# A decoder layer on eight cores: weights laid out tile by tile in memory instead of in pairs of tiles

## What was changed

The host stores the stream tile by tile: a pair is two blocks of 128 partitions by 4 KB, one behind the other, in place of 128 partitions by 8 KB. A load of two tiles still moves 1 MB into the same slot with one instruction, now as 256 runs of 4 KB instead of 128 of 8 KB. A load of one tile reads one block of 512 KB; before, it read 4 KB out of every 8 KB. The two tiles of recurrence gates are stored in the same manner. The order of the loads, their waits and all arithmetic stay.

```diff
-                sp.dma_start(slot_of(slot), src[kind][i]).then_inc(stream_loaded[slot], 16)
+                sp.dma_start(slot_of(slot).rearrange("p (c w) -> p c w", w=TW),
+                             src[kind][i].rearrange("c p w -> p c w")).then_inc(stream_loaded[slot], 16)
...
-                _, c0, _ = place(kind, t)
-                sp.dma_start(at_place(kind, t), src[kind][t // CH][:, c0:c0 + TW]).then_inc(loaded(kind, t)[0], 16)
+                sp.dma_start(at_place(kind, t), src[kind][t // CH][t % CH]).then_inc(loaded(kind, t)[0], 16)
...
     def pairs(t):
-        return t.reshape(-1, CH, P, TW).transpose(0, 2, 1, 3).reshape(-1, P, CH * TW)
+        return t.reshape(-1, CH, P, TW)
...
-        "gates": np.concatenate([a["w_rgate"][0], a["w_igate"][0]], 2).transpose(1, 0, 2).reshape(1, P, CH * TW),
+        "gates": np.concatenate([a["w_rgate"][0], a["w_igate"][0]], 2).reshape(CH, KC // CH, P, 2 * P).transpose(0, 2, 1, 3).reshape(1, CH, P, TW),
```

## The program it belongs to

```python
proj = x @ w_in[l]                                   # 1024 x 7168
...                                                  # RG-LRU branch and short-conv branch
u = causal_dwconv(lru_in, lru_conv_w[l]) + lru_conv_b[l]
h = rg_lru(u, w_rgate[l], b_rgate[l], w_igate[l], b_igate[l], lru_lambda[l])
y_lru = (jax.nn.gelu(lru_gate) * h) @ w_lru_out[l]
y_sc = (sc_b * causal_dwconv(sc_c * sc_h, sc_conv_w[l])) @ w_sc_out[l]
x = layer_norm(DN_ALPHA * x + merged @ w_mix_out[l], ln1_g[l], ln1_b[l])
...                                                  # cross-attention on 256 memory tokens: w_q, w_k, w_v, w_xo
x = layer_norm(DN_ALPHA * x + att @ w_xo[l], ln2_g[l], ln2_b[l])
gate = causal_dwconv(x @ w_ffn_gate[l], ffn_conv_w[l]) + ffn_conv_b[l]
ffn = (jax.nn.gelu(gate) * (x @ w_ffn_up[l])) @ w_ffn_down[l]      # 1024 x 3072 x 1024
x = layer_norm(DN_ALPHA * x + ffn, ln3_g[l], ln3_b[l])
```

## The kernel as it stood

| | us |
|---|---|
| three runs, median (lowest to highest) | 350.68 (349.5 to 355.02) |
| the profiled execution, its own time | 350.26 |
| its span, slowest core (all cores) | 348.1 (339.8 to 348.1) |
| TensorE busy, share of the span | 296.4, 85% |
| the load queue, share of 16 DMA engines | 86.8%, 100.00 MB |
| loads of two tiles | 83 + 8, of 1024 KB |

### Profiler output for the unedited kernel

How to read it: one execution, slowest core, us unless ns; L and a number is a source line. 1 busy time by engine, 2 the same in 40 slices (tenths; PEclk the granted TensorE clock), 3 DMA queues, 4 the chain that set the end, 5 groups by cost and what they waited for, 6 DMA issues and landing times.

```text
span 348.1 us, 10560 instructions; the slowest of 8 cores (339.8 to 348.1 us)
## 1 busy us (share of the span) xinstructions
PE 296.4 (85%) x4836; PEld 243.0 (70%) x4836; DVE 145.4 (42%) x298; ACT 130.2 (37%) x239; POOL 13.0 (4%) x43
## 2 busy tenths in 40 slices
PE   7386979999798999777776497977999999999992
PEld 7275868888786988777676497977857668575550
DVE  2354446777686776831463213100524020211215
ACT  3424647668567477501062112111134130321310
POOL 0051000000000000000110000000210000000000
PEclk9997889999998999898998989897888888888886
DMA  7999999999999899991999999999999999999701
GB/s 150 286 354 303 340 328 342 328 334 332 345 336 333 282 298 276 330 336 52 301 311 337 337 330 353 331 328 330 315 281 348 324 352 332 331 344 348 281 2 30
DMA packets 15500, 103.82 MB, mean 298 GB/s; under 512 B 1760, under 2 KB 1888, under 8 KB 3552
## 3 DMA queue, kind: packets, MB, share of 16 engines
q1 hardware_dynamic: 14704, 100.00, 86.8%
q10 hardware_dynamic: 752, 3.15, 3.1%
HBM read 102.88 MB, written 0.26 MB: 296 GB/s over the span
## 4 chain that ended last, share of the span: by engine, by line
PE 79%; issue 9%; DMA 5%; SPq 3%; DVE 2%; ACT 1%; DVEq 0%
PE ps L515 39%; PE ps L726 8%; PE ps L529 7%; PE ps L708 7%; PE ps L530 7%; PE ps L531 7%; DMA ring<-in_stream 5%; PE ps L719 2%; SPq L480 1%; SPq L475 1%; PE ps L606 1%; SPq L486 1%; SPq L470 1%; PE ps L756 1%; DVE stats L1251 0%
## 5 line engine op out<-in xcount | busy, mean ns | idle before, releaser
L515 PE MATMUL ps<-act,ring 128*64 128x68 f32 x1984 | 74.9, 243 | 17.7 <-issue 17.4
L515 PEld LDWEIGHTS ps<-act,ring 128*64 128x64 f32 x1984 | 72.3, 156 | 21.5 <-issue 20.2
L515 PE MATMUL ps<-xw,ring 128*64 128x68 f32 x1536 | 49.0, 225 | 6.1 <-DMA ring<-in_stream 3.8
L515 PEld LDWEIGHTS ps<-xw,ring 128*64 128x64 f32 x1536 | 47.2, 139 | 9.6 <-DMA ring<-in_stream 4.8
L529 PE MATMUL ps<-x_hi,lw_hi 128*128 128x512 f32 x64 | 26.5, 415 | 6.5 <-DVE x_lo L1010 3.7
L530 PE MATMUL ps<-x_lo,lw_hi 128*128 128x512 f32 x64 | 25.9, 405 | 0.0
L531 PE MATMUL ps<-x_hi,lw_lo 128*128 128x512 f32 x64 | 25.8, 403 | 0.0
L708 PE MATMUL ps<-ring,act 128*64 128x512 f32 x88 | 24.2, 699 | 0.0
L1042 DVE SCALAR_TENSOR_TENSOR u<-ps,par,u 128x511 f32<-128x511 f32 (+2 forms) x24 | 18.0, 749 | 13.3 <-ACT u L865 12.7
L726 PE MATMUL ps<-ring,hf 128*64 128x256 f32 (+1 forms) x108 | 20.6, 528 | 0.0
L529 PEld LDWEIGHTS ps<-x_hi,lw_hi 128*128 128x128 f32 x64 | 13.0, 203 | 10.4 <-DVE x_lo L1010 4.6
(11 more groups left out here) (194 smaller groups left out, 437.1 us busy)
## 6 DMA issues: line engine op xcount, KB each, us to landing
ring<-in_stream SPq DMA_DIRECT2D x83, 1024.0 KB, 18.7
more<-in_stream SPq DMA_DIRECT2D x8, 1024.0 KB, 17.3
ring<-in_xt SPq DMA_DIRECT2D x3, 512.0 KB, 10.3
ring<-in_stream SPq DMA_DIRECT2D x2, 512.0 KB, 9.3
ring<-in_gates SPq DMA_DIRECT2D x2, 512.0 KB, 19.0
mem_t<-in_memt ACTq DMA_DIRECT2D x1, 1024.0 KB, 11.2
mem_n<-in_memn ACTq DMA_DIRECT2D x1, 1024.0 KB, 17.8
mask<-in_masks ACTq DMA_DIRECT2D x1, 512.5 KB, 9.2
```

Source lines behind the costliest of these rows:

```text
L515: ins = mm(o[c:c + COLS], w[:, c:c + COLS], rhs, start=first, stop=last)
```

## Timing with the edit

The kernel now needs 0.52% more time.

Slower by half a per cent: 352.14 us against 350.23 us, medians of 20 runs each; the ratio is 1.0052, with a 95% interval of 1.0027 to 1.0076, so 1 to 3 us. The profiled execution took 351.14 us, its span is 349.1 us (342.8 to 349.1 over the cores).

What follows compares the result with a forecast made beforehand. The prediction took loads to bound the kernel up to about 250 us, TensorE after; 95 MB of paired loads take 284 us at 336 GB/s either way, a difference of 0 to 3 us, giving 351 us, range 342 to 361.

Steps and rivals of the forecast that it cites:

- no change that counts: Whole kernel: 351 us, 342 to 361; chances 0.56 within 2%, 0.2 faster and 0.24 slower by over 2%.
- The engines' time goes by bytes, and the extra packets should be all but hidden: Paired loads: runs of 4 KB or less carried at about the rate of 8 KB; difference 0 to 3 us.
- Loads set the pace up to about 250 us: Before 250 us: weight arrival sets the time, DMA engines busy all the time from 60 to 100 us at 336 GB/s.
- From 250 us on a slightly other rate disappears behind TensorE.: From 250 us: TensorE is the limit, 39.51 us busy of 40, so a slightly different load rate is hidden.
- The slower side, a cost per packet: Some 230 us paced by loads: rate falls 4.5%, as 321 to 336 GB/s, about 361 us; chance 0.24 over 2% slower.
- The faster side: Start may save a microsecond; pair blocks read at a better rate give perhaps 8 us, 343 us; chance 0.2 over 2% faster.

## Looking back

### Why the prediction was right in its time and wrong in two steps

The main cause of the measured 0.5% is the number of packets, by way of the rate of the loads behind the merge of the branches. With 256 runs of 4 KB in place of 128 of 8 KB, the loads ran at 323.6 instead of 335.1 GB/s (60 to 100 us, mean of eight cores). A kernel that kept the old place of the weights and only cut the runs to 4 KB, by a gap of 256 bytes, ran at 329.1 GB/s where runs of 8 KB ran at 339.4 on the same chip; cut to 2 KB it ran at 313.8 and took 362.29 us, by the ratio 3.9% more than before. Each extra packet cost its engine 10 to 14 ns, of which 9 show in the median packet (309 ns with 8 KB, 159 with 4 KB, 84 with 2 KB). Whether that time passes in the DMA engine or in the memory was not tested. The tile-by-tile place in memory adds little, 0.018 of 0.114 us per load.

- **The time, 351 us with 342 to 361, and "no change that counts".** Right: 352.14 us, ratio 1.0052 (1.0027 to 1.0076).
- **"The engines' time goes by bytes, and the extra packets should be all but hidden"; 0 to 3 us in all.** The step is wrong. It was read from the first microseconds, where 378 GB/s stood for 14 to 16 us. That stretch is 2 us long, in the ramp at the start, and the same window gave 401 GB/s after the change; it can't show 3%. The 4 us stretch from 12 to 16 us, with 321 GB/s, shows it no better: after the change it had 367. From 60 to 100 us the loss is 3.4%, 0.11 us per load, which would be 10 us over 91 loads. It is not there all the time: from 180 to 200 us and from 240 to 280 both kernels loaded at the same rate (334.9 GB/s, and 323.6 against 324.0). From the merge to 320 us the loads lost 2.5 us. Why the cost doesn't show in those two stretches stays open.
- **Loads set the pace up to about 250 us.** Only in part. Between 120 and 140 us the DMA share was 0.94, and between 150 and 170 us the DMA engines of the kernel before stood idle for 7.3 us, because the next load may not start before the merge. What the first 42 loads lost (0.65 MB at 100 us) was made up there: at 160 us as much had arrived as before, and the merge came at the same time (164.6 against 164.7 us). The prediction did not price this pause, which the page of the kernel before shows as a dip to 52 GB/s.
- **"From 250 us on a slightly other rate disappears behind TensorE."** Wrong, and here the change loses its time: the loads are 0.84 MB (2.5 us) behind at 320 us, and the last product of the down projection ends 2.2 us later on the mean of the cores (one execution of each kernel). The step rested on one core at a granted clock of 0.81, whose TensorE was busy 39.51 of 40 us. Four cores of the same execution ran at full clock from 290 to 320 us and waited 4.2 to 5.4 us for loads in the down projection already before the change; on these four that product ends 2.9 us later after it.
- **The slower side, a cost per packet, at 361 us.** The mechanism was right. Its rate came near (3.4% against the assumed 4.5%), by luck, since the 321 GB/s that it was taken from became 367 after the change. The size in time was wrong: it took 230 us as paced by loads. When runs of 2 KB (a rate 7% lower) were used for the first 42 loads alone, the kernel became 1.4% slower, for the last 49 alone 2.8%; at the dose of the change the first half cost nothing that the traces show, but the times do not tell the halves apart: with the change in the first half alone the kernel took 1.0001 of the time before, in the second alone 0.9990, each known to 0.8%.
- **The faster side: the start may save a microsecond, the two blocks may be read at a better rate.** Neither showed. The first load that TensorE waits for was there at 30.9 us against 30.4 before (core 4), and the blocks were read a little slower than runs of 4 KB side by side (327.2 against 329.1 GB/s).

So it was partly luck that the total came out right: two errors ran against each other, a cost per packet that was thought hidden, and slack ahead of the merge that was not counted.

The Trainium skill, "DMA: Bandwidth & Descriptors", section "Why small descriptors are slow (HBM only)", puts a fixed overhead of about 3 cycles on each packet. The traces agree in that a part of a packet's time does not depend on its size, 9 ns by the medians; how long such a cycle is, no run here shows. The same section of the Trainium skill says that joining consecutive descriptors into one packet is only worth it where a descriptor has 256 bytes or less. No run here joins any; from runs of 8 KB to runs of 4 KB, far above that size, the rate fell by 3.4%. The section "Measured (HBM→SBUF, 128 partitions, SWDGE, issued from GpSimd)" of the same page of the Trainium skill advises transfers of 1 MiB or more. A paired load, here issued by SyncE, is 1 MiB both before and after, so that advice does not see this change, and the length of the runs inside the transfer counts beside it.

### What to carry to other kernels

Where a stream of loads keeps the DMA engines busy, give each partition the longest run that the order of use allows: from 60 to 100 us 8 KB instead of 4 KB was worth 3.4% of the rate here, 8 KB instead of 2 KB 7%. Before a lower rate is turned into time, look for the places where the stream pauses or waits for slots: here lateness ahead of the pause was made up as far as the pause was long enough, and lateness behind it reached the end for the most part. And before calling a stage bound by TensorE, look at all cores and their granted clocks, not at the slowest core alone.

### What was not expected of the hardware

From 60 to 100 us the cost of a packet is not hidden although all eight cores stream at once and several loads are always under way (one arrives every 3.1 us and lands some 20 us after its issue): 14 ns per extra packet at 4 KB, 12 with the tiles side by side, 10.5 at 2 KB, and 9.3 at 2 KB on another chip (3.066 and 3.290 us per load there, from 342.0 and 318.7 GB/s, 24 extra packets). The median packet takes 309 ns for 8 KB, 159 for 4 KB and 84 for 2 KB, which is 37.5 ns per KB and 9 ns more each time. And the same work from 290 to 320 us ran on four cores at a granted clock of 0.81 in the one profiled execution, TensorE busy all 30 us, and on all eight at 1.00 in the other, TensorE busy 23 to 27 us with gaps for loads.
